# Larger batches of column-tiled matmuls per expert, eighteen weight buffers, and the last norm's sums on ScalarE

**Trace summary.** How to read it: one execution, slowest core, us unless ns; L and a number is a source line. 1 busy time by engine, 2 the same in 40 slices (tenths; PEclk the granted TensorE clock), 3 DMA queues, 4 the chain that set the end, 5 groups by cost and what they waited for, 6 DMA issues and landing times.

```text
span 2770.2 us, 49403 instructions
## 1 busy us (share of the span) xinstructions
PE 2672.8 (96%) x20657; PEld 2072.2 (75%) x20657; DVE 1850.9 (67%) x2264; ACT 1575.5 (57%) x2010; POOL 162.0 (6%) x145
## 2 busy tenths in 40 slices
PE   8999899998599999999999999999999999999997
PEld 8898777786477777777777777777777777777765
DVE  4330389857777776766776666676676767767688
ACT  3102488722466666666666666666666666656663
POOL 0100000000000000000000000000000000000033
PEclk9999999999799999999999999999999999999998
DMA  5000101233578787878878787878887787878795
GB/s 184 31 32 16 53 36 44 77 115 116 209 276 299 274 306 275 300 280 285 292 284 290 278 296 268 291 298 272 292 302 279 277 291 274 306 276 292 280 349 202
DMA packets 293147, 636.87 MB, mean 230 GB/s; under 512 B 21971, under 2 KB 68435, under 8 KB 292883
## 3 DMA queue, kind: packets, MB, share of 16 engines
q1 hardware_dynamic: 282268, 601.31, 59.9%
q0 software_dynamic: 9024, 26.87, 3.5%
q10 hardware_dynamic: 1632, 5.51, 0.5%
HBM read 607.34 MB, written 26.28 MB: 229 GB/s over the span
## 4 chain that ended last, share of the span: by engine, by line
PE 91%; DVE 4%; ACT 2%; issue 2%; DMA 1%; POOL 0%; SPq 0%; DVEq 0%; POOLq 0%; ACTq 0%
PE banks L717 17%; PE banks L456 14%; PE banks L674 12%; PE banks L675 11%; PE banks L676 11%; PE banks L693 11%; PE banks L730 6%; PE banks L565 2%; PE banks L554 2%; PE banks L538 1%; PE banks L705 1%; DVE w_parts L1011 1%; ACT probs L850 1%; ACT probsT L844 1%; DMA raw_units<-in_w_gate 1%
## 5 line engine op out<-in xcount | busy, mean ns | idle before, releaser
L1011 DVE TENSOR_TENSOR w_parts<-raw_units,w_parts 128x1024 fp32r<-128x1024 f32 x1056 | 1272.5, 1222 | 590.9 <-ACT w_parts L956 552.5
L956 ACT CAST w_parts<-raw_units 128x1024 fp32r<-128x1024 f32 x1056 | 1108.1, 1055 | 746.8 <-PE banks L676 379.8
L674 PE MATMUL banks<-w_parts,xs_parts 128*128 128x512 f32 x1408 | 560.6, 398 | 4.8 <-DVE w_parts L1011 4.7
L675 PE MATMUL banks<-w_parts,xs_parts 128*128 128x512 f32 x1408 | 550.1, 391 | 0.0
L676 PE MATMUL banks<-w_parts,xs_parts 128*128 128x512 f32 x1408 | 550.0, 391 | 0.0
L717 PE MATMUL banks<-w_parts,h_parts 128*128 128x512 f32 x2112 | 503.2, 394 | 1.2 <-DVE w_parts L1011 1.2
L717 PEld LDWEIGHTS banks<-w_parts,h_parts 128*128 128x128 f32 x2112 | 390.2, 188 | 97.8 <-issue 16.3
L674 PEld LDWEIGHTS banks<-w_parts,xs_parts 128*128 128x128 f32 x1408 | 264.7, 188 | 99.0 <-issue 36.2
L693 PE MATMUL banks<-raw_units,xs_short 128*32 128x256 f32 (+1 forms) x6144 | 324.2, 363 | 0.0
L676 PEld LDWEIGHTS banks<-w_parts,xs_parts 128*128 128x128 f32 x1408 | 265.0, 188 | 56.4
L675 PEld LDWEIGHTS banks<-w_parts,xs_parts 128*128 128x128 f32 x1408 | 265.0, 188 | 52.2
(11 more groups left out here) (184 smaller groups left out, 1998.4 us busy)
## 6 DMA issues: line engine op xcount, KB each, us to landing
raw_units<-in_w_gate SPq DMA_DIRECT2D x352, 512.0 KB, 7.1
raw_units<-in_w_up SPq DMA_DIRECT2D x352, 512.0 KB, 7.9
raw_units<-in_w_down SPq DMA_DIRECT2D x352, 512.0 KB, 7.8
win_raw<-in_w_in SPq DMA_DIRECT2D x10, 1024.0 KB, 5.3
relT<-rel_bias SPq DMA_DIRECT2D x8, 960.0 KB, 4.3
x_rows<-x SPq DMA_DIRECT2D x10, 512.0 KB, 2.7
acc_rows<-ax SPq DMA_DIRECT2D x10, 512.0 KB, 3.0
fin<-acc_rows POOLq DMA_DIRECT2D x10, 512.0 KB, 8.5
```

The source lines that it names most:

```text
L674: nc.tensor.matmul(out, xs_parts[:, HI, k, :], w_hi, start=k == 0, stop=False)
L675: nc.tensor.matmul(out, xs_parts[:, LO, k, :], w_hi, start=False, stop=False)
L956: nc.scalar.copy(w_parts[:, HI, n % SPLIT, :], raw[:, n % RING, :]).then_inc(s_hi, 1)
L1011: return nc.vector.tensor_tensor(out, whole, high.bitcast(F32), ALU.subtract)
```

**Old kernel.**

| | before |
|---|---|
| median of 3 runs | 2771.04 us (2770.0 to 2772.46) |
| the profiled execution: time, span | 2772.06 us, 2770.2 us |
| PE busy, 1500 to 1628 us | 128.00 of 128 us |
| DVE busy, the same 128 us | 88.11 us |
| ACT busy, the same 128 us | 81.02 us |
| granted clock of the whole execution | 0.984 |
| split of one unit: ACT, DVE | 1055 ns, 1222 ns |
| last norm, DVE: two bn_stats, bn_aggr, one affine pass | 1.21, 0.21, 1.15 us |
| a scalar_tensor_tensor of 1024 columns (DVE xs L1346, on the chain) | 1.29 us |

**Task.**

```python
def expert_choice_moe(x, w_router, w_gate, w_up, w_down):
    ...
    cap = EC_CAPACITY_FACTOR * n // N_EXPERTS          # 32 rows (prompt), 128 rows (sample)
    aff = jax.nn.softmax((xt @ w_router).astype(jnp.float32), axis=-1)
    gates, idx = lax.top_k(aff.T, cap)
    xs = xt[idx]
    def expert(args):
        xe, wg, wu, wd = args                          # 1024x2816, 1024x2816, 2816x1024
        return (jax.nn.silu(xe @ wg) * (xe @ wu)) @ wd
    ...
x = layer_norm(DEEPNORM_ALPHA * x + ffn, ln2_g[l], ln2_b[l])
```

**Change tried.** The ring grows from 16 to 18 buffers and the nine short batches become six (units 0-11, 12-23, 24-35, 36-43, 44-55, 56-65). The turns of chunks 0, 1 and 2 move to units 19, 27 and 31; none of the six stands directly before a short batch any more. The last norm no longer uses bn_stats: ScalarE makes the sum and the sum of squared deviations in two passes with `accum_out`, each with an output tile of its own, GpSimd makes the mean and the reciprocal deviation, and VectorE applies them in two scalar_tensor_tensor passes. ScalarE's normalising pass is gone. The four buffers of that norm leave the ring's room.

```diff
-RING = 16
+RING = 18
-BATCH_ENDS = [7, 15, 23, 31, 39, 43, 51, 59, 65]
+BATCH_ENDS = [11, 23, 35, 43, 55, 65]
-TURN_AT = [8 * c + 15 for c in range(NC - 2)] + [47, 51]
+SHORT_BATCH = [min(i for i, b in enumerate(BATCH_ENDS) if b >= end) for end in CHUNK_END]
+TURN_AT = [19, 27, 31, 39, 47, 51]
-FIN_AT = [16, 20, 25, 29, 34, 38, 43, 47, 52, 56]
+FIN_AT = [15, 19, 24, 28, 33, 37, 42, 46, 51, 56]
...
-        fin = [place(f"fin{i}", at, D) for i, at in enumerate((16384, 17408, 18432, 51392))]
+        fin = [place(f"fin{i}", at, D) for i, at in enumerate((43712, 46784, 51392, 45760))]
+        sums_out = place("sums_out", 18432, D)
...
+                if u == 16:
+                    sp.wait_ge(s_idx, 1)
...
-            def normalise(i):
-                act.wait_ge(s_frs, i + 1)
-                nc.scalar.activation(fin[i % FIN_RING], fin[i % FIN_RING], ACT.Identity,
-                                     bias=nmr[:, i:i + 1], scale=rstd[:, i:i + 1]).then_inc(s_norm, 1)
+            def final_sum(i):
+                act.wait_ge(s_acc[i % FIN_RING], 16 * (i // FIN_RING + 1))
+                if i:
+                    act.wait_ge(s_fsq, i)
+                nc.scalar.activation(sums_out, fin[i % FIN_RING], ACT.Identity, bias=0.0, scale=1.0, accum_out=fsum[:, i:i + 1]).then_inc(s_fsum, 1)
+
+            def final_squares(i):
+                act.wait_ge(s_fmean, i + 1)
+                nc.scalar.activation(sums_out, fin[i % FIN_RING], ACT.Square, bias=nmean[:, i:i + 1], scale=1.0,
+                                     accum_out=fsq[:, i:i + 1]).then_inc(s_fsq, 1)
...
-                    if u - 7 in CHUNK_END:
-                        silu_short(e, CHUNK_END.index(u - 7))
+                    for c in range(NC):
+                        if u == BATCH_ENDS[SHORT_BATCH[c]] + 6:
+                            silu_short(e, c)
...
             def final_affine(i):
...
-                link(nc.vector.tensor_tensor(t, t, ln2_g, ALU.mult))
-                nc.vector.tensor_tensor(t, t, ln2_b, ALU.add).then_inc(s_fin, 1)
+                link(nc.vector.scalar_tensor_tensor(t, t, nmean[:, i:i + 1], ln2_g, ALU.add, ALU.mult))
+                nc.vector.scalar_tensor_tensor(t, t, rstd[:, i:i + 1], ln2_b, ALU.mult, ALU.add).then_inc(s_fin, 1)
```

More of the change, by code:

```diff
@@ L172, in build @@
         aff_e = place("aff_exp", 19872, 2, EXPERTS)
-        gates = place("gates", 19904, 2, EXPERTS)
-        idx = place("idx", 19952, 3, EXPERTS)[:, :, :].bitcast(U32)
+        gates = place("gates", 52864, 2, EXPERTS)
+        idx = place("idx", 52896, 3, EXPERTS)[:, :, :].bitcast(U32)
         sm = place("softmax_small", 20032, 4)
@@ L181, in build @@
         xs_short = place("xs_short", 50368, KT, P)
[L182 to L187, removed]
+        h_parts = place("h_parts", 34816, 2, FT, CAP_S, dt=F32R)
+        h_short = place("h_short", 40448, FT, CAP_P)
+        sg = place("silu_gate", 41152, 2, CHUNK)
+        hid = place("hidden", 42176, 2, CHUNK)
+        sg_p = place("silu_gate_short", 43200, 2, P)
+        hid_p = place("hidden_short", 43456, 2, P)
         xs = place("xs", 44736, D)
@@ L194, in build @@
         rows_p = place("last_rows_short", 50112, QUARTER)
-        fin = [place(f"fin{i}", at, D) for i, at in enumerate((16384, 17408, 18432, 51392))]
[L197 to L200, removed]
+        fin = [place(f"fin{i}", at, D) for i, at in enumerate((43712, 46784, 51392, 45760))]
+        fin_stats = place("fin_stats", 52848, 2, 6)
+        idx_four = place("idx_four", 52948, 4)[:, :].bitcast(U32)
+        out_idx = place("out_idx", 52944, 2)[:, :].bitcast(U32)
+        nmean = place("minus_mean", 52832, TILES)
+        sums_out = place("sums_out", 18432, D)
+        fsum = place("fin_sum", 52960, TILES)
+        fsq = place("fin_squares", 52976, TILES)
         id4 = place("quarter_rows", 17408, P)
@@ L256, in build @@
         s_acc = [sem(f"acc_in{i}") for i in range(FIN_RING)]
-        s_fst, s_frs, s_norm, s_fin = sem("fin_stats_done"), sem("fin_rstd"), sem("normalised"), sem("fin_ready")
+        s_fst, s_frs, s_fsum, s_fmean, s_fsq, s_fin = (sem("last_stats_done"), sem("fin_rstd"), sem("fin_sum_done"), sem("fin_mean"),
+                                                       sem("fin_squares_done"), sem("fin_ready"))
         s_ln2, s_out = sem("ln2_in"), [sem(f"out_stored{i}") for i in range(FIN_RING)]
@@ L679, in short_gate_up @@
             def short_gate_up(e, end):
-                first = BATCH_ENDS[BATCH_ENDS.index(end) - 1] + 1 if end > 7 else 0
+                first = BATCH_ENDS[BATCH_ENDS.index(end) - 1] + 1 if end != BATCH_ENDS[0] else 0
                 if first == 0:
@@ L910, in silu_short @@
                 n4 = CHUNKS[c][1] // 4
-                act.wait_ge(s_raw, e * NB + BATCH_ENDS.index(CHUNK_END[c]) + 1)
+                act.wait_ge(s_raw, e * NB + SHORT_BATCH[c] + 1)
                 if e * NC + c >= 2:
@@ L977, in _ @@
                         xs_copy(e + 1)
[L978 to L982, removed]
+                    if e == EXPERTS - 1 and u in FIN_AT:
+                        final_sum(FIN_AT.index(u))
+                    if e == EXPERTS - 1 and u - 2 in FIN_AT:
+                        final_squares(FIN_AT.index(u - 2))
+                    if e == EXPERTS - 1 and u - 9 in FIN_AT:
+                        store(FIN_AT.index(u - 9))
         @block.vector
@@ L1286, in hidden_short @@
                 dve.wait_ge(s_silu_p, e * NC + c + 1)
+                if e * NC + c >= 2:
+                    dve.wait_ge(s_hT, e * NC + c - 1)
                 nc.vector.tensor_tensor(hid_p[:, c % 2, 0:n4], sg_p[:, c % 2, 0:n4], psum[:, short_bank(e, c), n4:2 * n4], ALU.mult).then_inc(s_mul_p, 1)
@@ L1293, in hidden_low @@
                     h_parts[:, HI, f0:f0 + nf, :]).then_inc(s_hid, 1)
[L1295 to L1303, removed]
             def final_affine(i):
@@ L1307, in final_affine @@
                     dve.wait_ge(s_ln2, 32)
-                dve.wait_ge(s_norm, i + 1)
+                dve.wait_ge(s_frs, i + 1)
                 t = fin[i % FIN_RING]
-                link(nc.vector.tensor_tensor(t, t, ln2_g, ALU.mult))
-                nc.vector.tensor_tensor(t, t, ln2_b, ALU.add).then_inc(s_fin, 1)
+                link(nc.vector.scalar_tensor_tensor(t, t, nmean[:, i:i + 1], ln2_g, ALU.add, ALU.mult))
+                nc.vector.scalar_tensor_tensor(t, t, rstd[:, i:i + 1], ln2_b, ALU.mult, ALU.add).then_inc(s_fin, 1)
             for e in range(EXPERTS):
@@ L1321, in _ @@
                         hidden(e, CHUNK_END.index(u - 7))
-                    if u - 8 in CHUNK_END:
-                        hidden_short(e, CHUNK_END.index(u - 8))
+                    for c in range(NC):
+                        if u == BATCH_ENDS[SHORT_BATCH[c]] + 6:
+                            hidden_short(e, c)
                     if u - 7 in TURN_AT:
@@ L1327, in _ @@
                         xs_low(e + 1)
[L1328 to L1331, removed]
+                    if e == EXPERTS - 1 and u - 6 in FIN_AT:
+                        final_affine(FIN_AT.index(u - 6))
             def last_stats(rows, count, mv_t):
@@ L1348, in _ @@
             dve.wait_ge(s_rows15, 32)
-            dve.wait_ge(s_fst, TILES)
-            dve.wait_ge(s_norm, TILES)
             dve.wait_ge(s_raw, EXPERTS * NB)
+            dve.wait_ge(s_out[3], 16 * ((TILES - 3 + FIN_RING - 1) // FIN_RING))
             for g in range(4):
@@ L1431, in final_rstd @@
             def final_rstd(n, t, rows):
-                pool.wait_ge(s_fst, n + 1)
-                if n:
-                    pool.wait_ge(s_frs, n)
+                pool.wait_ge(s_fst, n - TILES + 1)
+                pool.wait_ge(s_frs, n)
                 link(nc.gpsimd.tensor_scalar(veps[0:rows], mv[0:rows, t, 1:2], EPS, None, ALU.add))
@@ L1440, in _ @@
             for i in range(TILES):
-                link(final_rstd(i, i, P))
-                nc.gpsimd.tensor_scalar(nmr[:, i:i + 1], mv[:, i, 0:1], rstd[:, i:i + 1], -1.0, ALU.mult, ALU.mult).then_inc(s_frs, 1)
+                pool.wait_ge(s_fsum, i + 1)
+                nc.gpsimd.tensor_scalar(nmean[:, i:i + 1], fsum[:, i:i + 1], -1.0 / D, None, ALU.mult).then_inc(s_fmean, 1)
+                pool.wait_ge(s_fsq, i + 1)
+                if i:
+                    pool.wait_ge(s_frs, i)
+                link(nc.gpsimd.tensor_scalar(veps, fsq[:, i:i + 1], 1.0 / D, EPS, ALU.mult, ALU.add))
+                nc.gpsimd.tensor_tensor(rstd[:, i:i + 1], veps, half_neg, ALU.pow).then_inc(s_frs, 1)
                 if 2 <= i < TILES - FIN_RING + 2:
```

**After the run.** The kernel needs nearly the same time, 0.47% more.

The changed kernel took 2784.07 us (median of 5 runs, 2778.99 to 2787.54) against 2770.28 us before (5 runs, 2769.18 to 2772.46): 0.47% slower, ratio 1.0047 with a 95% interval of 1.0036 to 1.0059. The profiled execution of the change took 2783.54 us.

What follows compares the result with a forecast made beforehand. TensorE was taken to bound the expert stage. Fewer batches save 17.8 us, lone turns give back 9.6 us, net about 8 us; the last norm adds 3 us: 2761 us predicted, range 2748 to 2775.

Steps and rivals of the forecast that it cites:

- The gains that it counted: Expert stage: 17.8 us from fewer short batches, net about 8 us after 9.6 us given back; last expert: 3 us.
- It holds, barely: Weight loads after a batch of twelve: six units ahead last about 8.2 us, the seventh is ready after about 6 us.
- The fixed cost of a batch: Column-tiled batches on TensorE, three fewer in each of 16 experts: 0.37 us each, 48 x 0.37 = 17.8 us saved.
- The split of the 0.37 into parts: Per short batch on TensorE: 0.26 us of drain plus 0.11 us for the slow first split matmul; one step 0.052 us.
- The lone turns: Five turns an expert no longer stand before a batch: estimated 80 x 0.12 = 9.6 us given back on TensorE.
- The prediction's way to a slower end: Expert stage: a lone turn costs 0.37 us (29.6 us against 17.8), gathers delay loads; near 2781 us; slower 0.18.
- The last norm: Last expert: VectorE does some 11 us less for ten tiles, so TensorE waits less for splits; counted as 3 us.
- had been forecast at 1 us: Last short batch: it may wait 1 us for its loads.

**Why the prediction was wrong.**

It forecast 2761 us, a gain of about 10 us; the change took 2784.07 us, a loss of 13.8 us. The gains that it counted are real, and together they are larger than forecast. What it failed to see are new waits and a later start, which took more than these gains. The gains were measured in separate runs; no run has them all without the waits.

**The main cause of the loss.** The kernel turns each chunk of hidden rows, that is, it transposes them on TensorE in a pair of PSUM banks, and ScalarE and VectorE copy them out. A raw buffer is free again only after the batch that reads it, and eighteen buffers less a batch of twelve leave six units ahead, where sixteen less eight left eight. ScalarE's splits then wait for weights: 536 us in all against 105 us. The splits stay early enough for TensorE in the middle experts (but for 0.8 us in all), but the copies of the turned hidden rows stand in the same queues, behind the splits of the sixth and seventh unit after the turn. They free the PSUM pair of chunk 1, which TensorE needs at unit 32, only five units after that turn at its new place (nine before). So TensorE waits 0.3 to 1.8 us there in every middle expert; the first expert's wait was 2.4 us. Two cures show it, each by itself. With the copies placed behind the split of the fifth unit, and nothing else changed, the kernel took 2762.61 us instead of 2784.07, and the fourteen middle experts 1751.1 us instead of 1765.0, though the weights still came as late. With twenty buffers, the start's loads held back and the old last norm, copies at the changed place, the fourteen took 1748.5 us and the kernel 2754.31 us; the start and the norm lie outside these fourteen, so there the ring alone makes the difference. With sixteen buffers and nine batches the late turns alone did nothing measurable (2772.35 us against 2770.46 us for the kernel before in the same rounds). It takes both the late weights and the short distance.

**The step that failed: of the ring, "It holds, barely".** The prediction added no time for late weights in the middle experts. Its estimate compared when the seventh unit is split, about 6 us after the release, with when TensorE wants it, after 8.2 us. That sum was not far off: 0.13 us after the release the load was issued, and the first cast of new weights started 3.95 us after it (1893.92 to 1897.87 us); the cast and the subtraction put the split at 6.3 us. For the middle experts' splits it held. The error is that it asked only about the splits. What else stands in the two queues, in places counted in units, was never given a deadline of its own. The runs showed in its place 11.0 us of waits at unit 32 in the fourteen middle experts, and 13.9 us less for them once the copies stood earlier.

**The fixed cost of a batch: right.** The forecast was 0.37 us a batch. With twenty buffers and no waits, fourteen experts got 13.35 us shorter; with 70 lone turns at 0.033 us (2.3 us, see below) added this is 15.7 us for 42 batches, 0.37 us each. The split of the 0.37 into parts was not right: batches of 64, 80 and 96 column tiles last 3.59, 4.45 and 5.32 us from their first start to the next split matmul's, so one step is 0.054 us, not 0.052, and the drain is about 0.13 us, not 0.26. Some 0.09 us at the batch's entry, left out by the prediction, makes up for most of it: from the last split matmul's start to the batch's it is 0.32 us (1494.74 to 1495.06 us in the kernel before), where 0.23 is usual. The Trainium skill, "TensorEngine Tiling (Array Packing)", Key Properties, says that a change of the tiling mode drains TensorE; the trace agrees, with the drain of 0.13 us in the 0.37 us of a batch, and behind transpositions on the whole array, which don't change the mode, the next split matmul starts 0.02 us after the last of them.

**The lone turns: mis-sized.** The forecast gave back 80 x 0.12 = 9.6 us. In the kernel before with only the turns of chunks 0 and 1 moved, which makes 28 turns lone in fourteen experts, these took 0.93 us longer, 0.033 us each; by that the 80 cost 2.7 us. The prediction's way to a slower end, near 2781 us, rested on lone turns at 0.37 us and on gathers that delay the loads. The measured time lies near it, but by another mechanism: it was the loads that delayed the first gather, and the turns were cheap.

**The last norm: mis-sized.** The forecast was 3 us. With the norm alone (sixteen buffers, nine batches) the last expert and the end took 141.2 us instead of 150.2, and the kernel 2762.24 us. Only waits of TensorE were counted, and these did fall by the 3 us forecast (5.9 to 2.7 us). But behind the longest of them, 2.07 us until 2693.19 us in the kernel before, TensorE's granted clock was 0.50 (1.2 GHz) from 2693.6 to 2697.0 us, which costs about half of these 3.4 us; with the norm alone changed it was 1.00 from 2618 to 2740 us. And with the new norm VectorE is free sooner at the end: it took up the prompt's last rows 0.1 us after the last short batch, 1.8 us after it in the kernel before. The rest of the 9 us was not placed.

**And why nothing of it is seen in the change.** The last expert and the end took 150.3 us with six batches and the late turns but 139.2 us with nine batches and the old turns, all else equal. TensorE's waits there sum to 10.0 us (0.8 us with nine batches), and moving the copies earlier did not shorten this stage (152.9 us): here the splits themselves come too late. The DMA engines are busier there, 0.90 of the window against 0.82 in the last expert before the change and 0.80 in a middle one; that this makes the weights later still was not tested. One of these waits, 2.5 us for the last units before the last short batch, had been forecast at 1 us.

**The start: not forecast.** Two more units and the last norm's scale and shift, 2 MB, now wait for the indices and are issued together with the first gather. The timeline of the change shows the loads and the first use of the gathered rows:

```profile
721.20 0.37 SPq L431 DMA_DIRECT2D raw_units<-in_w_gate  x1
721.61 0.47 SPq L431 DMA_DIRECT2D raw_units<-in_w_up  x1
722.08 1.19 POOL L1408 DMA_INDIRECT xs<-x_rows,idx  x1 [39.21 <-DVE out_idx L1284]
722.12 0.47 SPq L433 DMA_DIRECT2D ln<-in_ln_g  x1
722.63 0.43 SPq L433 DMA_DIRECT2D ln<-in_ln_b  x1
730.94 1.94 PE L654 MATMUL banks<-ident,xs 128*128 128x128 f32 x8 [11.05 <-DMA xs<-x_rows,idx]
```

The gathered rows were used 8.86 us after the gather's issue, 4.95 us before the change, and 4.91 us again once these loads were held back until it had landed. In the eight traces it is 8.86 to 9.26 us in the three with such loads and 4.81 to 4.95 us in the five without. The Trainium skill, "DMA: Bandwidth & Descriptors", Queues, rings and completion order, says that each DMA engine serves its queues in turns, a packet at a time. By that rule a gather shares the engines with loads on another queue, and the trace agrees.

**What stays open.** 3.8 us of the profiled difference lie ahead of the experts, in code that did not change, where the clock was lower in one stretch. By the traces 11.3 - 3.8 = 7.5 us belong to the change; the medians differ by 13.8 us. How the difference of the medians divides between longer waits and the clock in the runs without a trace was not measured.

**What to carry to other kernels.**

When buffers are freed in larger batches, count what is left ahead of the consumer (ring minus batch), and give a deadline to every instruction in the engines that feed it, not only to the feed: a copy that frees a bank and stands behind a feed that has become late is late as well. Place such copies by what they release, as early as their input allows. A load that is not urgent shouldn't be released by the same event as a gather on which everything waits.

**What the runs showed of the hardware.**

- Five transpositions on the whole array between float32r matmuls, with no column-tiled batch behind them, cost 0.033 us beyond those in front of a batch (0.93 us for 28); a batch of column tiles has a fixed cost of 0.37 us.
- In three of eight profiled executions, the change among them, TensorE's granted clock was 0.76 or 0.77 from 48 to 58 us, though it was busy all that time and the instructions are the same as in the five others at 1.00; from 54 to 60 us it was 0.50, the 1.2 GHz level. All that follows came 3.3 to 4.3 us later (722.0 against 717.8 to 718.7 us). The cause is open.
- A long wait of TensorE can cost more than itself. In six of the eight traces there are, in the experts, eight stretches of 3.4 us at a granted clock of 0.50 (1.2 GHz). Each begins about the end of a wait of 1.85 to 4.06 us, from 0.4 us before it to 1.5 us after it; it costs about half its length. Four waits of 2.29 to 2.45 us had none. The two traces whose longest wait is 0.7 and 1.4 us have no such stretch.
- In two ACTIVATE passes with a sum, ScalarE also runs a read of its accumulator of 0.18 to 0.20 us behind each.
